# Group B's spatial gating placed among its attention merge, with buffers of its own

### What does this kernel compute?

```python
h = rmsnorm(x, norm_g)
q, k, v, r, a_low, gu, gv, xq, gates = split_columns(h @ w_in)
branch_a = (rmsnorm(gla_chunked(q, k, v, log_a, s0)) * silu(r))          # 2048 wide
# spatial gate, 1024 wide, chunks of 128 positions, 4 groups of 256 channels
vn = layernorm(gelu(gv), ln_g, ln_b)
mixed = einsum('gts,bnsgd->bntgd', tril(w_s), vn) + b_s
branch_b = gelu(gu) * mixed
branch_c = memory_attention(xq, mem_k, mem_v)                            # 4 heads, 1024 wide
g = sigmoid(gates + b_gate)
merged = g[0] * (branch_a @ w_br_gla) + g[1] * (branch_b @ w_br_gmlp) + g[2] * (branch_c @ w_br_xattn)
x = x + merged @ w_out
# experts: 128 rows of u_tab and of v_tab for each token
e = top16(product keys, 8 heads)
x = x + sum(gate_e * gelu(u_e . h2) * v_e),   h2 = rmsnorm(x)
y = rmsnorm(x)
```

### Which lines change?

- Group B's spatial stage is cut into steps that are called after blocks of the attention merge, on TensorE (`pe_spatial_b`) and on VectorE (`dve_spatial_b`); ScalarE's part keeps its order.
- Group B's normalization rows (`lnrow_b`) and the spatial result (`brs_b`) get buffers of their own; before, the result was written over the attention's output `brb`, which had to wait until the attention merge had read it.
- The spatial weights and the residual `x1b` are loaded once the first merge's products are out, and the gate's inputs and the normalization rows once the last attention scores are out. Before, `x1b` was issued after two blocks of the attention merge and the others at the attention's end.
- Five rows are taken out of the merge: two beside the first spatial steps, three beside the last three outputs. The rows up to `U_ROWS` are then consumed in the table.

```diff
@@ -288,6 +288,8 @@
         gv_b = sb("gv_b", [P, 8, WB], F32, R_M + 50176)
         gu_b = sb("gu_b", [P, 8, WB], F32, R_M + 58624)
         lnrow = sb("lnrow", [P, 2, 1024], F32, R_M + 67072)
+        lnrow_b = sb("lnrow_b", [P, 2, 1024], F32, R_M + 24576)
+        brs_b = sb("brs_b", [P, 8, WB], F32, R_M + 50176)
         vn = sb("vn", [P, 2, 1024], F32, R_M + 75264)
         gated = sb("gated", [P, 2, 8, CH], F32, R_M + 83456)
         wspat = sb("wspat", [P, HEADS, CH], F32, R_M + 92416)
@@ -2309,8 +2311,6 @@
                 load_b(sp, place_b(n) + 3)
                 if n == N_R:
                     stored_b(sp, N_R - N_XQ)
-                if n == N_BC + 2:
-                    sp.dma_start(x1b[:], ins["xbT"]).then_inc(x1_loaded, 16)
                 if n == N_BA + 3:
                     sp_attention_first(sp, GB)
                 if n >= N_BA:
@@ -2343,7 +2343,7 @@
                 nc.scalar.activation(gate_b(j), psum[:, 6 + j % 2, 0:WB], ACT.Sigmoid,
                                      bias=pcols[:, C_BG + j:C_BG + j + 1]).then_inc(gate_made, 1)
 
-        def dve_merge_b(dve, n0, n1, beside, rows):
+        def dve_merge_b(dve, n0, n1, beside, rows, after=lambda n: None):
             for n in range(n0, n1):
                 for j, (row, _) in enumerate(outputs_of(n)):
                     q = out_b(n) + j
@@ -2359,8 +2359,9 @@
                     if n0 > N_BA:
                         dve.drain()
                         nc.vector.tensor_tensor(merged[:, row, 0:WB], merged[:, row, 0:WB], zst[:, k % 2, 0:WB], ALU.add)
-
-        def pe_merge_b(pe, blocks, acts):
+                after(n)
+
+        def pe_merge_b(pe, blocks, acts, after=lambda n: None):
             for n in blocks:
                 if n < N_BA:
                     gates_b_pe(pe, n - N_R)
@@ -2378,6 +2380,9 @@
 
         def gu_of(g):
             return gu_b if g.b else gu
+
+        def lnrow_of(g):
+            return lnrow_b if g.b else lnrow
 
         def sp_spatial_weights(sp, g):
 
@@ -2388,16 +2393,14 @@
 
         def sp_spatial(sp, g):
 
-            if g.samples:
-                sp.wait_ge(att_scores, 1 + HEADS)
-            else:
-                sp.wait_ge(att_out, g.h0 + HEADS)
-                sp_spatial_weights(sp, g)
+            sp.wait_ge(att_scores, 1 + g.h0 + HEADS)
             for dst, n in ((gv_of(g), N_GV), (gu_of(g), N_GU)):
                 src = z_b[:, n:n + 8, :] if g.b else z[n:n + 8].rearrange("n p t -> p n t")
                 sp.dma_start(dst[:], src).then_inc(guv_loaded, 16)
-            sp.dma_start(lnrow[:, 0, :], ins["ln_g"].partition_broadcast(P)).then_inc(sp_loaded, 16)
-            sp.dma_start(lnrow[:, 1, :], ins["ln_b"].partition_broadcast(P)).then_inc(sp_loaded, 16)
+            if g.b:
+                sp.wait_ge(state_stored, 32)
+            sp.dma_start(lnrow_of(g)[:, 0, :], ins["ln_g"].partition_broadcast(P)).then_inc(sp_loaded, 16)
+            sp.dma_start(lnrow_of(g)[:, 1, :], ins["ln_b"].partition_broadcast(P)).then_inc(sp_loaded, 16)
 
         SPW_LOADS = (48, 80)
 
@@ -2441,14 +2444,17 @@
             if k in (2, 4, 6):
                 pe_mix(pe, GA, (k - 2) // 2)
 
-        def pe_spatial(pe, g):
-            pe.wait_ge(evac_done, out_b(N_BB))
-            pe.wait_ge(guv_loaded, 64)
-            for u in range(g.units):
-                pe_turn_gv(pe, g, u)
-            pe.wait_ge(sp_masked, 3)
-            for u in range(g.units):
-                pe_mix(pe, g, u)
+        def pe_spatial_b(pe, k):
+
+            if k == 0:
+                pe.wait_ge(guv_loaded, 64)
+                for u in range(2):
+                    pe_turn_gv(pe, GB, u)
+            if k == 2:
+                pe.wait_ge(sp_masked, 3)
+                pe_mix(pe, GB, 0)
+            if k == 4:
+                pe_mix(pe, GB, 1)
 
         def act_spatial_beside(act, k):
 
@@ -2478,9 +2484,7 @@
         def gated_hi(act, g, u):
             rows, tok = unit(u)
             act.wait_ge(sp_gated, g.u0 + u + 1)
-            if g.b:
-                act.wait_ge(out_ready, out_b(N_BB))
-            dst = brb[:, :, tok] if g.b else brs[0][:, :, tok]
+            dst = brs_b[:, :, tok] if g.b else brs[0][:, :, tok]
             nc.scalar.activation(dst, gated[:, u % 2, :, 0:rows], ACT.Copy).then_inc(br_hi, 1)
 
         def dve_spatial_masks(dve, g):
@@ -2516,12 +2520,12 @@
             halves = v.rearrange("p (b f) -> p b f", b=2)
             for b in (slice(0, 1), slice(1, 2)) if u == 2 else (slice(0, 2),):
                 nc.vector.scalar_tensor_tensor(out=halves[:, b, :], in0=banks_sp(u)[0:rows, b, :], scalar=small[0:rows, 12:13],
-                                               in1=lnrow[0:rows, 0, :].rearrange("p (b f) -> p b f", b=2)[:, b, :],
+                                               in1=lnrow_of(g)[0:rows, 0, :].rearrange("p (b f) -> p b f", b=2)[:, b, :],
                                                op0=ALU.subtract, op1=ALU.mult)
             dve.wait_ge(root_out, ROOTS_SP[g.b] + u + 1)
             nc.vector.reciprocal(small[0:rows, 15:16], small[0:rows, 14:15])
             dve.drain()
-            nc.vector.scalar_tensor_tensor(out=v, in0=v, scalar=small[0:rows, 15:16], in1=lnrow[0:rows, 1, :],
+            nc.vector.scalar_tensor_tensor(out=v, in0=v, scalar=small[0:rows, 15:16], in1=lnrow_of(g)[0:rows, 1, :],
                                            op0=ALU.mult, op1=ALU.add).then_inc(sp_vn, 1)
 
         def gate_gv(dve, g, u):
@@ -2565,17 +2569,20 @@
             if k == 7:
                 gated_lo(dve, 2)
 
-        def dve_spatial(dve, g):
-            dve.wait_ge(vn_stored, 16)
-            dve_spatial_masks(dve, g)
-            dve.wait_ge(sp_loaded, 64)
-            dve.wait_ge(guv_loaded, 64)
-            for u in range(g.units):
-                norm_gv_first(dve, g, u)
-                norm_gv_second(dve, g, u)
-                if u > 0:
-                    gate_gv(dve, g, u - 1)
-            gate_gv(dve, g, g.units - 1)
+        def dve_spatial_b(dve, k):
+
+            if k == 0:
+                dve.wait_ge(vn_stored, 16)
+                dve.wait_ge(sp_loaded, 64)
+                dve.wait_ge(guv_loaded, 64)
+                norm_gv_first(dve, GB, 0)
+                norm_gv_second(dve, GB, 0)
+                dve_spatial_masks(dve, GB)
+            if k == 1:
+                norm_gv_first(dve, GB, 1)
+                norm_gv_second(dve, GB, 1)
+            if k in (3, 5):
+                gate_gv(dve, GB, (k - 3) // 2)
 
 
 
@@ -3626,6 +3633,9 @@
             sp_out(sp)
             sp_project_b(sp)
             sp_merge_b(sp, FIRST_MERGE_B)
+            sp.wait_ge(out_ready, out_b(N_BC))
+            sp_spatial_weights(sp, GB)
+            sp.dma_start(x1b[:], ins["xbT"]).then_inc(x1_loaded, 16)
             sp_spatial(sp, GB)
             sp_merge_b(sp, range(N_BC, N_OUT))
             sp_out_b(sp)
@@ -3682,9 +3692,8 @@
             dve_project_b(dve, beside)
             dve_merge_b(dve, N_BA, N_BC, beside, lambda k: 3 if k < GATES_B and k % 2 == 0 else 2)
             dve_attention(dve, GB, beside)
-            dve_merge_b(dve, N_BC, N_BB, beside, lambda k: 1)
-            dve_spatial(dve, GB)
-            dve_merge_b(dve, N_BB, N_OUT, beside, lambda k: 1)
+            dve_merge_b(dve, N_BC, N_BB, beside, lambda k: 0 if k in (18, 20) else 1, after=lambda n: dve_spatial_b(dve, n - N_BC))
+            dve_merge_b(dve, N_BB, N_OUT, beside, lambda k: 1 if k < 45 else 0)
             dve.drain().then_inc(merged_ready, 1)
             dve_out_b(dve, beside)
             assert 250 < gone[0] < 300, gone
@@ -3710,10 +3719,9 @@
             pe_merge_b(pe, FIRST_MERGE_B, bra_b)
             pe_attention(pe, GB)
             pe.wait_ge(br_hi, BR_A + HEADS)
-            pe_merge_b(pe, range(N_BC, N_BB), brb)
-            pe_spatial(pe, GB)
+            pe_merge_b(pe, range(N_BC, N_BB), brb, after=lambda n: pe_spatial_b(pe, n - N_BC))
             pe.wait_ge(br_hi, BR_A + HEADS + 2)
-            pe_merge_b(pe, range(N_BB, N_OUT), brb)
+            pe_merge_b(pe, range(N_BB, N_OUT), brs_b)
             pe_out_b(pe)
             pe_table(pe)
             pe_last(pe)
```

### What did one profiled run look like?

One profiled execution on the slowest core, in us unless ns is written; L12 is line 12 of the kernel. 1 busy time (PEld: TensorE's weight loads), 2 busy tenths in 40 slices (PEclk: granted clock), 3 DMA queues, 4 the chain that ended last, 5 costly groups with the idle time before them and its releaser, 6 DMA issues.

```text
span 4640.0 us, 61274 instructions
## 1 busy us (share of the span) xinstructions
PE 4125.0 (89%) x23624; PEld 3579.6 (77%) x23624; DVE 3099.4 (67%) x4558; ACT 918.0 (20%) x1338; POOL 1288.8 (28%) x822
## 2 busy tenths in 40 slices
PE   7999999999899989999887889999999999587555
PEld 7999999999789978877776778877777788353222
DVE  7433344435657557887566796888888667688776
ACT  4334434324333421110000000000000004000100
POOL 0000000000000014435331233444444331567665
PEclk9999999999899999999998999999999999787777
DMA  6555678765356569999997899999999997999998
GB/s 218 202 204 186 212 281 293 270 253 204 123 212 235 189 267 371 405 388 407 422 361 292 353 402 410 420 423 423 423 421 420 423 387 265 413 405 397 422 421 356
DMA packets 303268, 1529.06 MB, mean 330 GB/s; under 512 B 36394, under 2 KB 108538, under 8 KB 134948
## 3 DMA queue, kind: packets, MB, share of 16 engines
q0 software_dynamic: 114288, 830.54, 43.4%
q1 hardware_dynamic: 188772, 695.78, 39.7%
HBM read 1450.06 MB, written 76.13 MB: 329 GB/s over the span
## 4 chain that ended last, share of the span: by engine, by line
PE 55%; DMA 26%; DVE 8%; issue 4%; POOL 2%; DVEq 2%; ACT 2%; SPq 0%; ACTq 0%; POOLq 0%
PE psum L582 28%; DMA sb_raw_u<-in_wstream 11%; PE psum L648 9%; PE psum L3318 9%; DMA sb_ring<-in_peer_v,sb_idx_all 7%; DMA sb_ring<-in_peer_u,sb_idx_all 3%; POOL sb_ring L3132 2%; DMA sb_raw<-in_wstream 2%; PE psum L3574 2%; PE psum L2331 1%; DVE sb_acc L3158 1%; DVE sb_ring L3153 1%; PE psum L3556 1%; DVE sb_acc_b L3475 1%; DVE sb_split L566 1%
## 5 line engine op out<-in xcount | busy, mean ns | idle before, releaser
L582 PE MATMUL psum<-sb_actr,sb_split 128*128 128x264 f32 x7344 | 913.3, 286 | 29.5 <-DVE sb_split L566 18.4
L582 PEld LDWEIGHTS psum<-sb_actr,sb_split 128*128 128x128 f32 x7344 | 903.1, 190 | 33.9 <-issue 18.9
L566 DVE TENSOR_TENSOR sb_split<-sb_raw,sb_split 128x2048 fp32r<-128x2048 f32 x201 | 460.5, 2291 | 630.4 <-ACT sb_split L562 629.9
L3043 POOL DMA_INDIRECT sb_ring<-in_peer_u,sb_idx_all x256 | 428.8, 1675 | 1118.8 <-PE psum L582 519.8
L3158 DVE SCALAR_TENSOR_TENSOR sb_acc<-sb_ring,sb_coef,sb_acc 128x2048 f32<-128x2048 f32 x256 | 601.9, 2351 | 136.1 <-DMA sb_ring<-in_peer_v,sb_idx_all 122.7
L3153 DVE CUSTOM_DVE_ANT_0 sb_ring<-sb_ring,sb_htok 128x2048 f32<-128x2048 f32 x264 | 595.3, 2290 | 121.0 <-DMA sb_ring<-in_peer_u,sb_idx_all 115.1
L3043 POOL DMA_INDIRECT sb_ring<-in_peer_v,sb_idx_all x256 | 392.4, 1533 | 719.0 <-DVE sb_acc L3158 632.0
L3574 PE MATMUL psum<-sb_ring,sb_diag 128*128 128x512 f32 x512 | 350.9, 849 | 234.7 <-DMA sb_ring<-in_peer_v,sb_idx_all 228.5
L3475 DVE SCALAR_TENSOR_TENSOR sb_acc_b<-sb_ring,sb_coef_b,sb_acc_b 128x2048 f32<-128x2048 f32 x192 | 451.4, 2351 | 132.9 <-DMA sb_ring<-in_peer_v,sb_idx_all 119.5
L3132 POOL DMA_INDIRECT sb_ring<-in_peer_v,sb_idx_all x256 | 435.7, 1702 | 267.7 <-DVE sb_acc_b L3475 144.2
L3318 PE MATMUL psum<-sb_h2b,sb_raw_u 128*128 128x256 f32 x2048 | 456.2, 381 | 25.8 <-DMA sb_raw_u<-in_wstream 23.8
(11 more groups left out here) (447 smaller groups left out, 4512.9 us busy)
## 6 DMA issues: line engine op xcount, KB each, us to landing
sb_raw<-in_wstream SPq DMA_DIRECT2D x398, 1024.0 KB, 7.5
sb_raw_u<-in_wstream SPq DMA_DIRECT2D x64, 1024.0 KB, 23.0
sb_states<-in_state SPq DMA_DIRECT2D x32, 512.0 KB, 3.9
sb_states_t<-in_stateT SPq DMA_DIRECT2D x32, 512.0 KB, 4.2
out_gla_s<-sb_states SPq DMA_DIRECT2D x32, 512.0 KB, 3.1
dram_z<-sb_zst SPq DMA_DIRECT2D x121, 132.0 KB, 3.7
dram_z_b<-sb_zst SPq DMA_DIRECT2D x65, 128.0 KB, 1.8
sb_vrow<-dram_v SPq DMA_DIRECT2D x8, 1024.0 KB, 5.7
```

The costliest lines, as they stand in the source:

```text
L566: nc.vector.tensor_tensor(split[:, slot, 1, :], raw[:, slot, :], split[:, slot, 0, :], ALU.subtract).then_inc(lo_ready, 1)
L582: last = nc.tensor.matmul(psum[:, bank, 0:ntok], w[a], acts(b, kt), start=(i == 0 and a == 0 and b == 0), stop=(i == len(kts) - 1 and a == 1))
L3043: nc.gpsimd.indirect_dma_start(ring[g % RING][:], None, ins[table], bass.IndirectOffsetOnAxis(ap=col, axis=0)) \
```

### How fast was the old version?

| what | value |
|---|---|
| time, median of 3 | 4645.15 us |
| profiled execution | 4642.09 us, span 4640.0 us |
| PE busy | 4125.0 us (89%) |
| DVE busy | 3099.4 us (67%) |
| ACT busy | 918.0 us (20%) |
| moved by DMA | 1529.06 MB, mean 330 GB/s |
| chain that ended last | PE 55%, DMA 26%, DVE 8% |

### What was predicted before the run?

The prediction took TensorE to bound the merge and full transfers to bound the table. From 4645 us it subtracted 35 for the merge and added 13 for the table: 4623 us, range 4607 to 4637.

### Faster or slower?

The kernel needs nearly the same time, 0.42% less.

The changed kernel takes 4620.86 us (median of 5 runs, 4618.72 to 4625.47) against 4644.33 us (median of 5, 4633.33 to 4648.11): a ratio of 0.9958, 95% interval 0.9946 to 0.9969. The ratio stands for some 20 us, the two medians differ by 23.5 us. The profiled execution has a span of 4616.9 us, against 4640.0 before.

The account below looks back on a forecast made before the run.

Parts of the forecast that it names:

- The merge becomes a TensorE stretch of 138 us instead of 173, a gain of 35 us: Group B's attention merge with the spatial stage: TensorE becomes the limit, 138 us against 173.3, a gain of 35 us.
- the forecast 124 to 131: TensorE's busy time in the merge in us: merge products 111, spatial products 13 to 20.
- stalls behind a head of the top-16 search: In the merge, TensorE waiting behind a VectorE search step; included in the 138 us taken for the stretch.
- The spatial products get cheaper because the clock no longer falls: Spatial products among the merge products: 13 to 20 us, against 20.2 us busy alone at a granted clock of 0.58.
- The wait of 8 us for weights goes: In the merge: about 46 MB remain, 110 us at 415 GB/s, so the 8.02 us wait should go.
- The 7.60 us ahead of the output projection shrink, as no row stands before the last outputs: At the merge's end: the 7.60 us wait before the output projection gets shorter; no new size given.
- Five rows cost the table 12.7 us: In the table, where transfers are full at 413 GB/s, five moved rows of 1.05 MB add 12.7 us.
- Everything between shifts as it is: Stages between the merge and the table keep their durations and only move in time; no change in size.
- VectorE has 113 us of work in the merge: In the merge: VectorE loses five rows of 2.35 us from 124.5 us and has 113 us left.
- the forecast -22: Whole kernel: the merge's gain of 35 us less the table's cost of 13 us.
- The strongest way to the other side, banks filling up behind VectorE's spatial work: In the merge: VectorE's spatial work delays evictions, four banks fill, only 10 us gained; 4650 us, within 0.2% 0.10, slower 0.03.

### Why was the prediction right, and where a step of it missed?

The forecast was 4623 us with a range of 4607 to 4637; measured were 4620.86 us. The main cause of the gain is the overlap: with the spatial steps put together again behind the attention merge and everything else of the change kept, the kernel took 4645.98 us, as much as the one before (ratio 1.0007, 0.9997 to 1.0016), and the stretch from the first merge product after the attention to the output projection (the merge, below) grew from 136.9 to 157.6 us. With the five rows left in the merge the same overlap brought the kernel from 4633.26 to 4612.08 us (ratios to the kernel before 0.9982 and 0.9936).

- **The merge becomes a TensorE stretch of 138 us instead of 173, a gain of 35 us: right in size, in part by luck.** It takes 136.9 us, a gain of 36.5. TensorE is busy 126.9 us of it, inside the forecast 124 to 131, and its waits fell from 34.9 to 10.0 us. But the parts were not those of the forecast. The spatial products take about 11 us and not 13 to 20, and the merge products 116.7 and not 111. The rest was to be stalls behind a head of the top-16 search; no such stall came, and in their place stand 8.1 us of waiting for weights, which the forecast had at nothing, and 1.9 us at the end.
- **What the overlap removed.** The forecast named TensorE's idle time and low clock in the gap, but not what the idle time was made of. With the spatial steps together behind the attention merge TensorE waited 18.46 us in one piece: 9.4 us of it was a head of the search on VectorE, some 4 a gathered row and evictions, 5 normalization and masking. In the kernel before, the longest wait, 9.3 us, was for three gathered rows and the evictions between them, behind such a head. Among the merge's products neither wait is left. Of the 20.7 us of the overlap, 16.2 are waiting and 4.5 TensorE's busy time.
- **The spatial products get cheaper because the clock no longer falls: right.** Alone in their gap, with TensorE idle for 18.46 us ahead of them, a pair of bias products took 2.07 us, at a granted clock of 0.50; the first pair among the merge products takes 1.12, at 1.00. The mean granted clock of the merge went from 0.86 to 0.96. The Trainium skill ("TensorE: Matmul & The Clock Gate", Part 1) has the engine run at either 1.2 or 2.4 GHz, depending on how busy it has been. The two clocks and the near doubling agree.
- **How the 36.5 us divide.** The runs with and without overlap and with and without the rows give the overlap 20.7 to 21.0 us, the five rows 8.0 to 8.3, and the early loads with the separate buffers 7.5. These last two were not taken apart from each other. Issuing the residual's load early alone, in the kernel before, shortened the stretch by 3.1 us in one profile, and the time by nothing clear of noise (4637.79 us, ratio 0.9992, 0.9982 to 1.0002); moving it back in the changed kernel cost nothing (135.3 us).
- **The wait of 8 us for weights goes: missed.** 8.1 us remain, in three pieces. The argument was that 46 MB in 138 us leave the transfers room. It was 48 MB, and 353 GB/s over the merge is indeed below the 416 of the table, but a mean over the stage says nothing about the moments at which a load is short of time.
- **The 7.60 us ahead of the output projection shrink, as no row stands before the last outputs: right.** 1.86 us remain, and with the five rows back in the merge it was 7.60 again.
- **Five rows cost the table 12.7 us: right.** It grew by 11.9 us (955.3 to 967.2), and with the rows back in the merge it was at 955.3 again. It moves 416 GB/s at a share of 1.01. The Trainium skill ("DMA: Bandwidth & Descriptors", Where 436 GB/s comes from) puts the ceiling of a core's 16 ports at 435 GB/s. The table agrees, being 4% below it.
- **"Everything between shifts as it is": this step failed.** The output projection grew by 8.1 us, 135.4 to 143.5. The top-16 search of the next tile is called by the count of rows, and with five rows fewer its next head slipped from the merge, where VectorE had time, to the start of the projection, where VectorE is the limit (128.8 us of work, TensorE waiting 20.50 us behind it instead of 10.24). With the later heads called five rows earlier the projection took 136.3 us, the merge 133.6 with the head in it, and the kernel 4603.93 us (ratio 0.9920, 0.9903 to 0.9936).
- **VectorE has 113 us of work in the merge: 104.2, for the same reason.** With the head back in, it has 112.4.
- **The total came out nearer than its terms, and that is luck.** The changed stretches give -17.6 us, 4.4 short of the forecast -22, because of the 8.1 us above. Another 5.5 us of the difference between the two profiles arise in the first 432 us of the span, far ahead of anything that the change moves; their cause is open. The ratio of the timed runs, 0.9958, is a gain of about 20 us.
- **The strongest way to the other side, banks filling up behind VectorE's spatial work: did not occur.** In the changed kernel's merge no wait of TensorE for an eviction is left; before, one took 4.4 us and one 9.3.
- **Not every part of the change helped.** With the five rows left in the merge and all else kept, the kernel took 4612.08 us (ratio 0.9936, 0.9919 to 0.9953) and its span was 8.2 us shorter: they save 8.0 us in the merge and cost 7.6 in the projection and 11.9 in the table.

### What carries over to other kernels?

A stage in which TensorE waits for VectorE costs more than its own work: here TensorE also waited out what VectorE still had to do ahead of the stage (a search step of 9.4 us, a gathered row), and the stage's own products then ran at the lower clock. Laid among another stage's products they took about half as long, and the waits were gone. Before work is moved out of one stage, price it where it lands: the table, whose transfers were full, took 11.9 us more for five rows of 1.05 MB. And where filler work is counted in items, taking some away shifts everything that is triggered by the count; look up which stage each trigger falls into afterwards.

### What was not expected of the hardware?

Putting a 10 us head of search back into the merge made that stretch 3.3 us shorter (133.6 against 136.9 us) while VectorE's work rose by 8.2 us. The waits for weights there fell with it, from 8.1 to 5.7 us, and VectorE's waits for gates from 15.1 to 2.5. Whether the head does that by spacing the gathers was not tried, and the cause stays open; each stretch is read from one profile, and 1.6 us of the 3.3 also appeared where only the residual's load was moved back. And a single 2.1 MB load, issued among the merge's loads, went with a 9.0 us wait for a gate and an 8.0 us wait for weights in the kernel before. In the changed kernel, with the other loads already out of the way, the same load at the same place cost nothing.
